# First half-sums of four projection tiles of head 1 moved among the conditioning groups, in an eight-core decoder layer

### Which function is being tuned?

```python
D_MODEL = 2048; H_A = H_R = 8; DH = 128; D_FF = 5632     # float32
mod = silu(cond) @ w_ada + b_ada                    # 24 column groups "ada", 4 MB each
sh1, sc1, g1, sh2, sc2, g2 = split(mod, 6)
u = x * (1 + sc1) + sh1                             # needs ada groups 0..3 (shift), 4..7 (scale)
qa, ka, va, fa, qr, kr, vr, gr, ga, gb = split(u @ w_in)
oa = forgetting_attention(qa, ka, va, logf, past)   # 8 heads of 128
ob = retention(rope(qr), rope(kr), vr) * silu(gr)   # 8 heads of 128
merged = sigmoid(ga) * (oa @ w_pa) + sigmoid(gb) * (ob @ w_pb)
x = LN(ALPHA * x + g1 * (merged @ w_o))
u2 = x * (1 + sc2) + sh2
a, b = split(u2 @ w_up);  h = gelu(causal_dwconv3(a)) * b
x = LN(ALPHA * x + g2 * (h @ w_down))
```

### What does the change do?

`SOONER = 1`: the first halves of head 1's four tiles are taken out of head 1's place and put among the ada groups, behind those of head 0. Two first halves now stand before each half of an ada group. A first half of head 1 is summed in one of the banks that the turning transposes use, ScalarE copies the sum to SBUF (`part`, scaled for `kr`), and when the second half has been multiplied, VectorE adds the two. The parts lie in space of later buffers. The other groups that stand between the tiles are dealt anew (`FILL_OF`), so that heads 1 to 7 have 3, 4, 5, 4, 4, 4 and 2 groups between their tiles, where it was 4, 4, 4, 4, 3, 3 and 3. For heads 0 and 1 a 1 MB buffer is no longer filled with the two halves of one tile by one DMA, but with the same halves of two tiles by two DMAs of 0.5 MB. A tile of head 2 or later waits for the last reader of its own buffer (`LAST_READ_BY`) and not for the head's last job. The bytes read from HBM stay the same, and so do the matmuls.

```diff
+SOONER = 1
+FILL_OF = [0, 3, 4, 5, 4, 4, 4, 2]
+TILES = ("ka", "va", "kr", "vr")
+
+
 def weave():
...
     ada = [whole("ada", g) for g in range(24)]
     half = [[(name, 0, c, 1) for name in TILES] for c in range(2)]
-    units = [ada[0], ada[4], ada[1], ada[5], ada[2], *half[0][0:2], ada[6], *half[0][2:4], ada[3], ada[7], ada[8]]
-    units += half[1]
+    tiles = [[[(name, h, c, 1) for name in TILES] for c in range(2)] for h in range(H)]
+    halves = [[(*u[0:2], 4 * n, 4) for n in range(2)] for u in ada]
+    units = [ada[0], ada[4], ada[1], ada[5], ada[2]]
+    early = [tiles[h][0][2 * n:2 * n + 2] for h in range(SOONER + 1) for n in range(2)]
+    late = [*halves[6], *halves[3], *halves[7]]
+    for n, pair_of_tiles in enumerate(early):
+        units += [*pair_of_tiles, late[n]]
+    units += [*late[len(early):], ada[8], *tiles[0][1]]
     rows_units = [whole(kind, g) for g in range(2) for kind in ("qr", "qa")] + [whole("gr", 0), whole("gr", 1)]
     rows_units += [whole(kind, g) for kind in ("ga", "gb") for g in range(4)]
...
     fill += [*rows_units[9:11], *ada[12:23], *rows_units[11:]]
     for h in range(1, H):
-        for n, name in enumerate(TILES):
-            between = fill.pop(0) if n < 3 or h <= 4 else None
-            units.append((name, h, 0, 1))
-            if between:
-                units.append((*between[0:2], 0, 4))
-            units.append((name, h, 1, 1))
-            if between:
-                units.append((*between[0:2], 4, 4))
+        of_head = tiles[h][1] if h <= SOONER else [tiles[h][c][n] for n in range(4) for c in range(2)]
+        between = [(*u[0:2], 4 * n, 4) for u in fill[:FILL_OF[h]] for n in range(2)]
+        fill = fill[FILL_OF[h]:]
+        for n, tile in enumerate(of_head):
+            first, end = (len(between) * m // len(of_head) for m in (n, n + 1))
+            units += [tile, *between[first:end]]
     units += fill
     pa, pb = ([whole(name, g, 4) for g in range(4)] for name in ("pa", "pb"))
...
 CHUNKS_OF = {"pa": 4, "pb": 4}
-TILES = ("ka", "va", "kr", "vr")
 KMAJOR = ("o", "down")
 LAST = {"o": 3, "down": NFF - 1}
...
 MOVED = ("c", "u_rows", "ln_c", "oa", "ob", "merged", "u2", "hidden")
 HEAD_JOBS = ["rows", "ret_scores", "scores", "ret_out", "probs_t", "attend"]
-HEAD_GAP = 5
+HEAD_GAP = [5] * H
 LAST_GAP = 2
...
         unit = (kind, index)
         if kind in TILES:
+            if first == 0 and 0 < index <= SOONER:
+                at(n + 1, "part", *unit)
             if first + count == 2:
                 out.append(("tile", *unit))
...
                         head_free = n + 14
                     head_free = max(n + 2, head_free)
-                    gap = LAST_GAP if index == H - 1 else HEAD_GAP
+                    gap = LAST_GAP if index == H - 1 else HEAD_GAP[index]
                     for job in HEAD_JOBS:
                         at(head_free, job, index)
...
 PAIR_AT = {u[:3]: m for m, u in enumerate(UNITS)}
-PAIR = [PAIR_AT[e[2], e[3], e[4] // 2] for e in SCHEDULE if e[0] == "chunk"]
-DONE = [max(n for n in range(CHUNKS) if PAIR[n] == m) for m in range(len(UNITS))]
+
+
+def loads():
+
+    out, of, half = [], [], []
+    open_load, at_once = {}, {}
+    for e in SCHEDULE:
+        if e[0] != "chunk":
+            continue
+        kind, index, c = e[2:]
+        m = PAIR_AT[kind, index, c // 2]
+        if kind in TILES and index <= SOONER:
+            if c not in open_load:
+                open_load[c] = len(out)
+                out.append([])
+            load = open_load[c]
+            out[load].append((CH * len(out[load]), m, CH * c))
+            half.append(len(out[load]) - 1)
+            if len(out[load]) == 2:
+                del open_load[c]
+        else:
+            if m not in at_once:
+                at_once[m] = len(out)
+                out.append([(0, m, 0)])
+            load = at_once[m]
+            half.append(c % 2)
+        of.append(load)
+    return out, of, half
+
+
+LOADS, PAIR, HALF_OF = loads()
+BYTES = [1 << 20] * len(LOADS)
+DONE = [max(n for n in range(CHUNKS) if PAIR[n] == m) for m in range(len(LOADS))]
 GROWN = PAIR[MERGE0] + PAIRS
...
     slot, leaves = [], []
     holds = {}
-    for m in range(len(UNITS)):
+    for m in range(len(LOADS)):
         free = m if m < PAIRS else (PAIRS + m - GROWN if GROWN <= m < GROWN + MORE else None)
         if free is None:
...
 SLOT, LEAVES = slots()
-FILLS = [SLOT[:m].count(SLOT[m]) for m in range(len(UNITS))]
-
-CHUNK_OF = [e[4] for e in SCHEDULE if e[0] == "chunk"]
+LANDS = [16 * sum(len(LOADS[q]) for q in range(m + 1) if SLOT[q] == SLOT[m]) for m in range(len(LOADS))]
+
 WHOLE = [e[2] not in TILES for e in SCHEDULE if e[0] == "chunk"]
 SPLIT_CHUNKS = [n for n in range(CHUNKS) if not WHOLE[n]]
...
 ADDED_NO = {e[1:]: k for k, e in enumerate(e for e in SCHEDULE if e[0] == "use" and e[1] not in ("ada", "a") + MOVED)}
 ROWS_NO = {e[1:]: k for k, e in enumerate(e for e in SCHEDULE if e[0] == "rows_of")}
-TURN_NO = {e[1:]: k for k, e in enumerate(e for e in SCHEDULE if e[0] == "turn")}
+TURN_NO = [e[1:] if e[0] == "turn" else e[2:4] for e in SCHEDULE
+           if e[0] == "turn" or (e[0] == "chunk" and e[2] in TILES and 0 < e[3] <= SOONER and e[4] == 0)]
+TURN_NO = {unit: k for k, unit in enumerate(TURN_NO)}
+TURNED_NO = {e[1:]: k for k, e in enumerate(e for e in SCHEDULE if e[0] == "turn")}
+ROWS_OF = {k: u for u, k in ROWS_NO.items()}
+PART_NO = {e[1:]: k for k, e in enumerate(e for e in SCHEDULE if e[0] == "tile" and 0 < e[2] <= SOONER)}
 GROUP_NO = {u[:2]: k for k, u in enumerate(u for u in ORDER if u[0] not in TILES + KMAJOR and u[2] == 0)}
 TILE_NO = {e[1:]: k for k, e in enumerate(e for e in SCHEDULE if e[0] == "tile")}
...
               "probs_t": "ret_state", "attend": "attend", "logits_turned": "logits_turned",
               "key_bias": "key_bias", "variance": "variance"}
+LAST_READ_BY = {"ka": "scores", "va": "kr_rows", "kr": "ret_scores", "vr": "ret_scores"}
 A_NO = {(WORK_A_JOB[e[0]], e[1]): k for k, e in enumerate(e for e in SCHEDULE if e[0] in WORK_A_JOB)}
 B_NO = {(WORK_B_JOB[e[0]], e[1]): k for k, e in enumerate(e for e in SCHEDULE if e[0] in WORK_B_JOB)}
...
     q_cross = place("q_cross", [P, H, R])
     q_fox = place("q_fox", [P, H, R])
+    g_ret_at = top[0]
     g_ret = place("g_ret", [P, H, R])
     g_exp_at = top[0]
     g_exp = place("g_exp", [P, H, R])
+    sig_at = top[0]
     sig_a = place("sig_a", [P, KD, R])
     sig_b = place("sig_b", [P, KD, R])
...
     bias_new = place("bias_new", [H, NEW])
     heads = place("heads", [64, (H - 1) * R + P], F32R)
+    oa_at, ob_at = top[0], top[0] + 1440
+    top[0] += 2 * 1440
     state = place("state", [P, H, DH])
     state_p = place("state_p", [P, H, DH])
     o_ret = place("o_ret", [P, H, R])
+    part_at = {("ka", 1): oa_at, ("va", 1): g_ret_at, ("kr", 1): g_exp_at, ("vr", 1): ob_at}
+    part_at.update({(name, 2): sig_at + 1088 * n for n, name in enumerate(TILES)})
+    part = {u: place(f"part_{u[0]}{u[1]}", [P, T], offset=at) for u, at in part_at.items()}
     f_hl_at = top[0]
     f_hl = place("f_hl", [P, (KD - 1) * 2 * H + P], F32R)
     o_cen = place("o_cen", [P, H, R], offset=f_hl_at)
     o_sq = place("o_sq", [P, H, R], offset=g_exp_at)
-    oa = place("oa", [P, H * R + PAD])
-    ob = place("ob", [P, H * R + PAD])
+    oa = place("oa", [P, H * R + PAD], offset=oa_at)
+    ob = place("ob", [P, H * R + PAD], offset=ob_at)
     sum_ext = place("sum_ext", [P, EXT])
     kv_own = place("kv_own", [P, 2, H, R])
...
         tile_read, rope_step, roped = sem("tile_read"), sem("rope_step"), sem("roped")
         own_kept = sem("own_kept")
+        part_added = sem("part_added")
         q_made, q_rope_step, q_roped, q_cross_made = sem("q_made"), sem("q_rope_step"), sem("q_roped"), sem("q_cross_made")
         q_fox_made = sem("q_fox_made")
...
         def chunk_landed(eng, n):
             m = PAIR[n]
-            eng.wait_ge(landed[SLOT[m]], 16 * (FILLS[m] + 1))
+            eng.wait_ge(landed[SLOT[m]], LANDS[m])
         def half_of(t, n):
-            at = CH * (CHUNK_OF[n] % 2)
+            at = CH * HALF_OF[n]
             return t[SLOT[PAIR[n]]][:, at:at + CH]
...
             return ACC[TILES.index(name)] if h == 0 else TILE[TILE_NO[name, h] % 2]
-        last_chunk = {}
+        last_chunk, first_chunk = {}, {}
         for e in SCHEDULE:
             if e[0] == "chunk":
                 last_chunk[e[2], e[3]] = e[1]
+                if e[4] == 0:
+                    first_chunk[e[2], e[3]] = e[1]
         last_tile_chunk = max(last_chunk["vr", H - 1], max(last_chunk[k, 3] for k in ("ga", "gb")))
         block = ctx.enter_context(nc.Block())
...
                     chunk_used(sp, DONE[LEAVES[m]])
-                before = m - (IN_FLIGHT if m < len(UNITS) - AT_END else IN_FLIGHT_AT_END)
+                before = m - (IN_FLIGHT if m < len(LOADS) - AT_END else IN_FLIGHT_AT_END)
                 if before >= 0:
```

(66 more changed lines are left out.)

### What does the profiler show before the change?

The page is one execution under the profiler, slowest core; times in us unless marked ns, Lnnn a source line. Parts: engine busy times, 40 slices in busy tenths (PEclk is TensorE's granted clock), DMA queues, the critical chain, the costliest instruction groups (busy, mean ns, idle before and its releaser), DMA issues.

```text
span 1132.4 us, 12477 instructions; the slowest of 8 cores (1121.0 to 1132.4 us)
## 1 busy us (share of the span) xinstructions
PE 897.3 (79%) x5014; PEld 433.9 (38%) x5014; DVE 189.1 (17%) x379; ACT 184.1 (16%) x365; POOL 132.6 (12%) x339
## 2 busy tenths in 40 slices
PE   4456689999999999999998867666666667766765
PEld 0015175665656666667653322222122112211222
DVE  0001033222233222222223202100000000000003
ACT  0001032322222222223222001100000000000002
POOL 3110230201001010101023000210111001110110
PEclk9977789999999999999999999999999999999998
DMA  9999999999999999999999999999999999999995
GB/s 281 327 343 344 329 338 304 304 327 314 322 339 328 342 333 337 347 325 339 329 344 339 339 345 343 335 343 343 339 343 346 327 342 345 335 343 337 315 347 201
DMA packets 54257, 373.85 MB, mean 330 GB/s; under 512 B 6546, under 2 KB 8254, under 8 KB 9528
## 3 DMA queue, kind: packets, MB, share of 16 engines
q1 hardware_dynamic: 52680, 369.95, 96.5%
q0 software_dynamic: 1088, 2.89, 0.9%
q10 hardware_dynamic: 432, 0.22, 0.1%
HBM read 371.19 MB, written 1.84 MB: 329 GB/s over the span
## 4 chain that ended last, share of the span: by engine, by line
DMA 57%; PE 41%; DVE 1%; ACT 1%; issue 1%; SPq 0%; ACTq 0%; DVEq 0%
DMA raw<-in_w 57%; PE bank L1268 38%; PE bank L1418 2%; PE bank L1274 1%; DVE w_lo L1013 0%; PE bank L1510 0%; ACT w_hi L836 0%; DVE r L1013 0%; ACT k_swap L836 0%; SPq L604 0%; ACT row_buf L836 0%; SPq L603 0%; DVE rstd L1013 0%; DVE mu_sq L1013 0%; SPq L606 0%
## 5 line engine op out<-in xcount | busy, mean ns | idle before, releaser
L1268 PE MATMUL bank<-raw,rows 128*64 128x512 f32 x1152 | 280.2, 605 | 85.8 <-DMA raw<-in_w 84.9
L1268 PE MATMUL bank<-raw,c_silu_of 128*32 128x512 f32 x768 | 140.3, 710 | 55.4 <-DMA raw<-in_w 52.0
L1268 PE MATMUL bank<-u_lo,w_hi 128*128 128x266 f32 x512 | 155.6, 304 | 12.8 <-DVE w_lo L1013 12.8
L1268 PEld LDWEIGHTS bank<-raw,rows 128*64 128x64 f32 x1152 | 71.4, 136 | 239.2 <-DMA raw<-in_w 110.1
L1268 PE MATMUL bank<-u_hi,w_hi 128*128 128x266 f32 x512 | 149.8, 293 | 0.0
L1268 PE MATMUL bank<-u_hi,w_lo 128*128 128x266 f32 x512 | 149.8, 293 | 0.0
L836 ACT ACTIVATE row_buf<-bank 128x512 f32<-128x512 f32 (+1 forms) x77 | 45.3, 590 | 484.8 <-PE bank L1268 484.8
L1268 PEld LDWEIGHTS bank<-u_lo,w_hi 128*128 128x128 f32 x512 | 100.3, 196 | 58.8 <-issue 57.1
L1268 PE MATMUL bank<-raw,hidden 128*64 128x512 f32 x352 | 87.6, 615 | 42.7 <-DMA raw<-in_w 42.6
L1013 DVE TENSOR_TENSOR w_lo<-raw,w_hi 128x1024 fp32r<-128x1024 f32 x64 | 81.7, 1282 | 223.3 <-ACT w_hi L836 223.3
L1069 DVE TENSOR_REDUCE added<-bank 128x168 f32<-128x336 f32 x41 | 20.8, 507 | 482.7 <-PE bank L1418 482.7
(11 more groups left out here) (256 smaller groups left out, 521.6 us busy)
## 6 DMA issues: line engine op xcount, KB each, us to landing
raw<-in_w SPq DMA_DIRECT2D x348, 1024.0 KB, 11.9
x<-in_x SPq DMA_DIRECT2D x1, 2128.0 KB, 21.8
consts<-in_consts SPq DMA_DIRECT2D x1, 656.0 KB, 11.8
state<-in_state POOLq DMA_DIRECT2D x1, 512.0 KB, 12.0
out_ret_prompt<-state_p SPq DMA_DIRECT2D x1, 512.0 KB, 9.8
out_ret_sample<-state SPq DMA_DIRECT2D x1, 512.0 KB, 10.4
out_kv_new<-kv_own SPq DMA_DIRECT2D x1, 336.0 KB, 7.9
consts<-in_consts SPq DMA_DIRECT2D x1, 282.0 KB, 14.2
```

Source lines behind the costliest of these rows:

```text
L1268: return nc.tensor.matmul(out, lhsT, rhs, start=start, stop=stop, skip_group_check=True)
```

### How fast was the old version?

| | us |
|---|---|
| median of 3 runs | 1182.7 |
| lowest and highest of them | 1134.79, 1198.99 |
| the profiled execution's own time | 1134.33 |
| span of the profiled execution, slowest core | 1132.4 |
| spans of the eight cores | 1121.0 to 1132.4 |

### What was expected?

Stream of weights was to bound the kernel to about 145 us, TensorE from 156 us, bytes in the end. Regaining 6.5 us plus perhaps half as much again gave an expected 8 us: 1182.7 to 1174 us, range 1117 to 1190.

### What happened to the run time?

Run time went up by 1.0%.

| | median, us | lowest to highest, us | ratio to before |
|---|---|---|---|
| before, 4 runs | 1158.74 | 1134.58 to 1198.99 | |
| changed kernel, 4 runs | 1146.27 | 1144.64 to 1147.71 | 1.0102, 95% interval [1.0077, 1.0126] |

The profiled execution took 1144.64 us, its slowest core 1142.8 us; before it was 1134.33 and 1132.4 us.

A forecast was written before the change was run, and what follows sets the result against it.

The forecast's parts named there:

- Loads in halves, all small: New in the change: four copies, four additions and loads in halves, all called small; no time was set for them.
- What bounds the kernel: Stream of weights sets the pace to about 145 us, TensorE from 156 us; bytes decide in the end, loads 57% of chain.
- Moving 96 matmuls relieves TensorE: Four first halves move from second stage into first: about 14.5 us of TensorE, not all of which comes back.
- 6.5 us that the stream had lost: In 160 to 240 us the stream, at 314 and 311 GB/s, can return to 340: 6.5 us regained.
- half as much again behind: In the windows behind 240 us, perhaps half of the 6.5 us more is regained; called an estimate.
- the buffers of head 0: The change also frees the buffers that held second halves of head 0; no separate size given.
- The way to the other side: Before 140 us tile work, banks and half-size loads stall the stream; head 1's later work overflows: 25 us, 1208; over 2% slower 0.09.
- The range: Whole kernel: 1117 to 1190 us, meant to span both levels of the earlier times, 1135 to 1199.
- within 2%: Whole kernel: outcome within 2% of before, given chance 0.79.

### Why the forecast had the wrong sign

**The main cause.** The kernel became 1.0% slower because its half loads of heads 0 and 1 read HBM in a pattern that runs at about half rate: rows of 4 KB whose starts are all 8 KB apart, and both halves that fill a buffer of the same kind (both first or both second). In 80 to 120 us the stream fell from 339 to 255 GB/s with the DMA engines 0.97 busy. With those halves laid side by side in HBM, so that one DMA of 1 MB loads both, and the order of work as in the changed kernel, it took 1129.6 us instead of 1146.3, ratio 0.9946 to before. With two DMAs kept and each half compact in HBM, the ratio was 0.9969. With only the halves of va and vr exchanged in HBM, so that a pair reads both kinds of 4 KB piece, it was 0.9977. In none of the three was the work of the compute engines changed.

**"Loads in halves, all small": this step failed, and with it the sign.** The forecast was a gain of 8 us. It counted DMAs and bytes and found nothing to price in the half loads, although the diff changes the source of each such load from a whole block of 1 MB to every other 4 KB of one. Their cost was about 1146.3 - 1129.6 = 16.7 us, nearly three times the gain. Nor could a better price for a small DMA have found it. In the kernel before, 8 MB of tiles loaded by two DMAs of 0.5 MB with rows of 4 KB cost nothing where the two covered the same block one behind the other (ratio 0.9994), nor with each half compact (1.0001).

**What bounds the kernel: held.** I said that loads set the pace up to about 145 us, TensorE from 156 us, and bytes in the end. The runs agree: the stream loses 18 us of data in 80 to 200 us, and behind it, in 200 to 600 us, it runs at 335 GB/s instead of 331 and gives back only some 5.

**Moving 96 matmuls relieves TensorE: held; the gain was 5.9 us, not 8.** I put them at 14.5 us of TensorE time. The gain was to be 6.5 us that the stream had lost in 160 to 240 us, and half as much again behind. With the halves laid side by side, TensorE was busy for 14.4 us less of 160 to 600 us, first before, then this kernel:

```profile
160.00:600.00 440.00, 435.58 (x2824) 275.69 (x2824) 121.07 (x233) 121.40 (x245) 49.59 (x73) 0.99 0.98 330
```

```profile
160.00:600.00 440.00, 421.15 (x2751) 270.69 (x2752) 116.09 (x231) 114.62 (x232) 48.42 (x72) 0.98 0.98 332
```

In 160 to 240 us the stream rose from 314 and 311 to 327 and 329 GB/s, which is 31 of the 55 GB/s that it had lost, or 3.6 of the 6.5 us. In 240 to 280 us it fell from 315 to 307 GB/s at a DMA share of 0.89; in 240 to 320 us its queue still waited 54.1 us for TensorE to free buffers (62.7 us before), and why so much is left was not tested. The kernel as a whole gained 1135.5 - 1129.6 = 5.9 us. With head 1's halves and the other groups back in their old places and the loads still one DMA of 1 MB, two runs took 1134.4 and 1136.2 us: the gain was gone, and the buffers of head 0 that this kernel still frees earlier, which I had named too, brought nothing that shows.

**The way to the other side: right words, wrong mechanism and size.** I had named doubled tile work, two shared banks and half-sized loads that stall the stream before 140 us, and later work of head 1 that no longer fits, at 25 us together. The kernel lost about 11. Tile work and banks cost nothing that shows (341 GB/s in 80 to 120 us with 246 matmuls there, against 184 before, once the halves lay side by side), the later work was the same in that faster kernel, and size alone costs nothing either.

**The range was luck.** The changed kernel's 1146 us lies inside my 1117 to 1190 us, and "within 2%" was my likeliest outcome. But the range was drawn around all times of the kernel before, 1135 to 1199 us, so it would have held a gain as well as this loss.

**Row pitch and the size of a DMA.** In "DMA: Bandwidth & Descriptors", section "Latency and other measured facts", the Trainium skill tells that a row pitch in HBM of large powers of two cuts the rate, offers the aliasing of HBM channels as an inference, and advises a pitch padded by a few KiB or contiguous tiles. Its lowest pitch is 512 KiB, and no run here has one so large. At the 8 KB of this case the stream ran at 255 GB/s, against 338 with compact halves; but at the same pitch it ran at 332 when the loads of a pair read opposite pieces, so the pitch alone was not the cause. The same page of the Trainium skill, section "Measured (HBM→SBUF, 128 partitions, SWDGE, issued from GpSimd)", has the rule to batch DMAs to 1 MiB or more. Taken as the reason here it would mislead: with 8 of 40 MB in halves of 0.5 MB, the kernel before streamed at 335 GB/s in 340 to 460 us, and at 336 without.

**What stays open.** That addresses are spread over parts of the memory by a bit worth 4 KB fits the changed kernel and its variants, but it was not shown; the runs show the pattern and its price. Two explanations were not told apart: that reading one kind of piece is slow by itself, or that two loads of one kind get in each other's way. All 8 cores read the pattern at about the same time (253 to 256 GB/s on each in 80 to 120 us), and whether it needs that was not tried. Compact or alternating halves came out at 0.9969 and 0.9977, one DMA of 1 MB at 0.9946, in different series; whether a small cost of the halves remains is open.

### What carries over to other kernels?

When a change splits a load, look at which HBM addresses are in flight together, not only at bytes and number of DMAs: a tensor whose halves are wanted at different times should be laid in HBM by halves, or with neighbours exchanged. In this case a window with a DMA share near 1 and falling GB/s (0.97 at 255) had slow transfers, and one with a falling share (0.89 at 307) waited for buffers; freeing TensorE can help only the second. A slow part and a good idea can come in one diff: measured apart, the order was worth -0.5% and the load pattern +1.5%.

### What was not expected of the hardware?

A packet of 4 KB took about 0.35 us in the changed kernel, nearly as long as one of 8 KB (0.38 us), but about 0.21 us when opposite pieces were read at the same time. Whole loads beside the halves were not slowed by the packet (0.39 us for 8 KB in 80 to 120 us); the half loads themselves take the time. In 160 to 170 us the queue moved almost nothing but second halves (345 packets of 4 KB, 12 of 8 KB), and this core ran at 152 GB/s, the eight at 152 to 177, where before they had 331 to 354. This core, first before, then after:

```profile
160.00:170.00 10.00, 10.00 (x86) 9.62 (x85) 2.51 (x5) 3.54 (x8) 2.13 (x3) 1.00 1.01 351
```

```profile
160.00:170.00 10.00, 6.07 (x31) 6.07 (x32) 2.36 (x2) 2.59 (x3) 5.60 (x8) 0.55 0.92 152
```

The packets of this core in that stretch, after:

```profile
DMA packets 448, 1.52 MB, mean 152 GB/s; under 512 B 91, under 2 KB 91, under 8 KB 436
```
